# Constant products on TensorE at the opening of the prompt attention in a two-layer decoder step

## The chip, the cores and the metric

The kernel runs on one core of a Trainium2 chip, as a single launch. The metric is the device time of one execution in microseconds (us). Before the change it is 3673.8 us, the median of three runs (3671.69 to 3677.97).

## What is computed

Two layers of a hybrid decoder, for a prompt of 512 tokens and for eight samples of one token each, with a model width of 1024, all in f32. A layer has three parallel token mixers (a recurrence, gated linear attention and a sparse attention called NSA), a merge, an output projection and a feed-forward part. The change touches only the NSA attention of the prompt, which runs once in each layer. Cut to what matters there:

```python
# compressed branch, for every head
p_cmp = masked_softmax(s - sl * dist, c_end <= q_pos);   o_cmp = p_cmp @ vc
# selected branch (all 8 blocks of 64 lie among the 16 that are taken) and window branch
p = masked_softmax(s - sl * dist, dist >= 0);            o_slc, o_win = p @ v
o = gates[..., 0:1] * o_cmp + gates[..., 1:2] * o_slc + gates[..., 2:3] * o_win
```

There are 16 query heads of 64 columns in 4 key/value groups, and `sl * dist` is the ALiBi bias.

## The kernel before, in words

The program is a row of blocks, each with one instruction list per engine, written out by hand and tied by counting semaphores. At the end of a block all engines meet. Within an engine the order is that of the loops below.

The prompt attention is the block at L2009. Its work is cut into 40 groups, `groups`, in the order of 4 query tiles `i` of 128 tokens, 2 halves of the heads `gp`, and 5 groups within each: one of the compressed branch (`br == 0`), two of the selected one and two of the window. So groups 0 to 9 are query tile 0, and groups 0, 5, 10, 15 are compressed ones. For query tile `i` a group of the other two branches sees (i + 1) x 128 keys.

One group goes through the engines like this:
- TensorE, `scores(g)`: products of queries and keys into PSUM banks 0, 1, 6 and 7 (L2030 for a compressed group, L2033 else, four units each of 64 rows).
- VectorE, `biased` (L2158) or `comp_biased` (L2172 to L2178): adds the bias, takes the extreme for the softmax, and counts `sa_read`. ScalarE, `exps` (L2104) or `comp_exps` (L2110): the exponential with its sum.
- VectorE, `roots` (L2198), the reciprocal, and GpSimd (L2239), which scales by reciprocal and gate and counts `sa_p`. For a compressed group VectorE does both (`comp_scale`, L2186 to L2193, counting `sa_r`).
- TensorE, `turn(g, half)`: transposes the probabilities into banks 2 and 3 (L2048 compressed, L2056 else). ScalarE and VectorE, `copy` (L2120 and L2208): copies them to SBUF.
- TensorE, `values(g)`: probabilities by values, summed over the five groups of a (tile, half) in bank 4 or 5 (L2072 compressed, L2078 else). After the fifth, ScalarE's `out(q)` (L2125) copies that bank to `ocT` and counts `sa_o`. With `q = 2 * i + gp` the bank is `4 + q % 2`.

TensorE's list begins with the scores of groups 0 to 2 (`AHEAD = 2`). Then, for each g: the transposes of group g, the values of group g - 1, the scores of group g + 3. VectorE and ScalarE bias and exponentiate group g + 2 around their copies of group g. `con` is the SBUF tensor of constants; its first 128 columns, `ident`, are the unit matrix. `pair` is PSUM, two banks each. SyncE issues one copy from memory to memory in this block (L2013), and no weight.

Of the kernel before, what the change touches and what calls it, by code (L numbers as in the profile page):

```python
# [199 lines left out]
def build(nc, A, O, C):  # L200
# [3 lines left out]
    def sem(name):  # L204
        if name not in sems:
            sems[name] = nc.alloc_semaphore(name)
        return sems[name]

    def sb(name, shape, dt=F32):
        return nc.alloc_sbuf_tensor(name, shape, dt)  # L210

    con = sb("con", [P, NCC])
# [17 lines left out]
    bank = [pair[i // 2][:, i % 2, :] for i in range(8)]  # L230
# [12 lines left out]
    def c(name, rows=P):  # L243
        a, w = CC[name]
        return con[0:rows, a:a + w]

    ident, ones, blk = c("ident"), c("ones"), c("blk")
# [24 lines left out]
    names = list(SLABS)  # L272
    TILES = tiles_of_layer()
    TI = {k: i for i, (k, _) in enumerate(TILES)}
    own_counts = {"act": [0], "dve": [0], "pool": [0]}

# [5 lines left out]
    def slab_view(name):  # L282
        _, _, rt, _, w = SLABS[name]
        i = names.index(name)
        return ring[:, i % NSLOT, 0:rt * w].rearrange("p (k n) -> p k n", k=rt)
# [67 lines left out]
    def wait_proj_bank(pe, key):  # L353

        i = TI[key] - 2
        if key[0] == "fd":
            i = TI[("fd", 0)] - 1 if key[1] < 4 else TI[key] - 4
        if i < 0:
            return
        for e in ("act", "dve"):  # L360
            if key[0] == "fd" or TILES[i][1] == e:
                pe.wait_ge(sem(f"proj_read_{e}"), sum(1 for _, x in TILES[:i + 1] if x == e))
# [220 lines left out]
    with nc.Block() as block:  # L583
        @block.sync
        def _(sp):
            sp.dma_start(con[:, :], C["con"]).then_inc(sem("io_moved"), 16)
            sp.dma_start(lmask_in, C["lmask"]).then_inc(sem("io_moved"), 16)
            sp.dma_start(pages[:, :], A["page_table"].rearrange("(a b) t -> a (b t)", a=1)).then_inc(sem("io_moved"), 16)

            for ct in range(NB // 2):  # L590
                for b2 in range(2):
                    src = A["page_table"][2 * ct + b2].unsqueeze(1).to_broadcast([NPG, 8]).unsqueeze(2)
                    sp.dma_start(pg_in[b2 * 64:b2 * 64 + 64, ct:ct + 1], src,
                                 allow_slow_non_contiguous=True).then_inc(sem("pages_in"), 16)
            sp.dma_start(pg_in[:, NB // 2:], A["page_table"].rearrange("(a b) t -> a (b t)", a=1)
                         .to_broadcast([P, NB * NPG])).then_inc(sem("pages_in"), 16)
            sp.dma_start(xr[:, 0:NT, :], A["x_prompt"][0].rearrange("(t p) n -> p t n", p=P)).then_inc(sem("io_moved"), 16)
            sp.dma_start(xr[0:NB, NT, :], A["x_sample"][:, 0, :]).then_inc(sem("io_moved"), 16)
# [94 lines left out]
    with nc.Fori(0, L) as l:  # L693
# [1282 lines left out]
        groups = []  # L1976
# [6 lines left out]
        def before(size, g):  # L1983
            return sum(size(x) for x in groups[:g])

        def n_units(x):
            return 2 if x[2] == 0 else 4
# [7 lines left out]
        def n_turns(x):  # L1995
            return 2 if x[2] and x[0] >= 2 else 1
# [12 lines left out]
        with nc.Block() as block:  # L2009
# [7 lines left out]
            @block.tensor  # L2017
            def _(pe):
                def scores(g):
                    i, gp, br, pp = groups[g]  # L2020
                    n = (i + 1) * P
                    for u in range(n_units(groups[g])):
                        a = u % 2
                        rows = slice(a * DH, (a + 1) * DH)
                        if g:
                            pe.wait_ge(sem("sa_read"), before(n_units, g - 1) + min(u + 1, n_units(groups[g - 1])))
                        out = bank[S_BANK[u]]
                        if br == 0:
                            for h in range(HPG):
                                last = pe.matmul(out[:, h * NCP:(h + 1) * NCP], NQ[rows, gp * 4 + h, i * P:(i + 1) * P],  # L2030
                                                 KCP[rows, gp, :], start=True, stop=True)
                        else:
                            last = pe.matmul(out[:, 0:n], NQ[rows, gp * 4 + 2 * pp + u // 2, i * P:(i + 1) * P],  # L2033
                                             KTR[br - 1][rows, gp, 0:n], start=True, stop=True)
                        last.then_inc(sem("sa_s"), 1)

                def turn(g, half):
                    i, gp, br, pp = groups[g]
                    packed = n_turns(groups[g]) == 1
                    for a in range(2):  # L2040
                        e = before(n_turns, g) + (0 if packed else half)
                        out = bank[2 + a]
                        if e and (half == 0 or not packed):
                            pe.wait_ge(sem("sa_pt_act" if a == 0 else "sa_pt_dve"), e)
                        if br == 0:
                            pe.wait_ge(sem("sa_r"), g + 1)
                            for h in range(HPG):
                                last = pe.transpose(out[0:NCP, h * P:(h + 1) * P],  # L2048
                                                    SC[:, g % NSL, 0, (a * HPG + h) * NCP:(a * HPG + h + 1) * NCP], ident)
                            last.then_inc(sem("sa_t_act" if a == 0 else "sa_t_dve"), 1)  # L2050
                            continue
                        u = 2 * half + a
                        pe.wait_ge(sem("sa_p"), before(n_soft, g) + u + 1)
                        at = half * (i + 1) if packed else 0
                        for kt in range(i + 1):
                            last = pe.transpose(out[:, (at + kt) * P:(at + kt + 1) * P],  # L2056
                                                SC[:, g % NSL, u, kt * P:(kt + 1) * P], ident)
                        if half == 1 or not packed:
                            last.then_inc(sem("sa_t_act" if a == 0 else "sa_t_dve"), 1)

                def values(g):
                    i, gp, br, pp = groups[g]
                    q = i * 2 + gp
                    out = bank[4 + q % 2]
                    for name in ("sa_pt_act", "sa_pt_dve"):
                        pe.wait_ge(sem(name), before(n_turns, g + 1))
                    if br == 0:
                        if q >= 2:
                            pe.wait_ge(sem("sa_o"), q - 1)
                        for a in range(2):  # L2070
                            h = 2 * gp + a
                            last = pe.matmul(out[a * DH:(a + 1) * DH, :], VCP[0:NCP, h * DH:(h + 1) * DH],  # L2072
                                             PT[g % 2][0:NCP, a, 0:512], start=True, stop=False)
                    else:
                        for kt in range(i + 1):
                            for a in range(2):
                                h = 2 * gp + a
                                last = pe.matmul(out[a * DH:(a + 1) * DH, 256 * pp:256 * pp + 256],  # L2078
                                                 VR[br - 1][:, kt, h * DH:(h + 1) * DH],
                                                 PT[g % 2][:, a, kt * 256:(kt + 1) * 256], start=False,  # L2080
                                                 stop=(br == 2 and pp == 1 and kt == i))
                    last.then_inc(sem("sa_pv"), 1)

                for g in range(AHEAD + 1):
                    scores(g)
                for g in range(NGR + 1):
                    if g < NGR:
                        turn(g, 0)
                        if groups[g][2] and n_turns(groups[g]) == 1:
                            turn(g, 1)  # L2090
                    if g:
                        values(g - 1)
                    if g < NGR and n_turns(groups[g]) == 2:
                        turn(g, 1)
                    if g + AHEAD + 1 < NGR:
                        scores(g + AHEAD + 1)
# [757 lines left out]
```

## Time and profile before

| | |
|---|---|
| median of three runs | 3673.8 us |
| the profiled execution, its own time | 3676.79 us |
| span of its trace, first to last instruction | 3674.8 us |
| mean granted TensorE clock, share of full | 0.955 |
| busy: TensorE products (PE) | 3424.9 us, 93% |
| busy: TensorE weight loads (PEld) | 2647.5 us, 72% |
| busy: VectorE (DVE) | 1851.1 us, 50% |
| busy: ScalarE (ACT) | 780.1 us, 21% |
| busy: GpSimd (POOL) | 327.4 us, 9% |
| prompt attention, layer 0 | about 764 to 940 us of the span |
| prompt attention, layer 1 | about 2584 to 2760 us of the span |

Times in the rows are microseconds from the start of the span, unless they are marked ns. A line such as L2033 is a line of the kernel as it stands before. PEclk is the granted clock of TensorE as a share of full speed: 1.00 is 2.4 GHz, 0.50 is 1.2 GHz. `[1.31 <-DVE arena L2158]` says that the engine stood idle for 1.31 us before the row, and that VectorE's L2158 ended the wait. A row of the timeline merges neighbours of one line; (x8) or x8 counts records. Products are pipelined and their ends are modelled, so an item's cost is better read from its start to the next item's start than from its own duration.

### The profile page before, as it was taken

To read this page: it belongs to the slowest core of one execution; us is meant where nothing else is said; L and a number is where in the kernel's file an instruction comes from. 1 tells how busy PE (TensorE), PEld (TensorE's weight loads), DVE (VectorE), ACT (ScalarE), POOL (GpSimd) and SP (SyncE) were. 2 spreads that over 40 slices of the span, in tenths; PEclk is the share of its full clock that TensorE was granted. 3 is DMA by queue.
4 is the path that set the end of the run, shared out by engine and by line. 5 is a ranking of instruction groups with operands and counts; after the bars stand their busy time and mean duration, and the time that the engine had idled before them with its cause. 6 is when DMAs were issued, how large, how long until landed. Compare 5 with 4: busy or idle time off the path is not lost. (4 is left out here: it accounts for less than half of the span.)

```text
span 3674.8 us, 46680 instructions
## 1 busy us (share of the span) xinstructions
PE 3424.9 (93%) x17688; PEld 2647.5 (72%) x17688; DVE 1851.1 (50%) x3941; ACT 780.1 (21%) x1594; POOL 327.4 (9%) x440
## 2 busy tenths in 40 slices
PE   6999899989879999999979998999898899999999
PEld 5876756655558887888868676566555688878887
DVE  4714634557445544555566156245663455345555
ACT  2322322146300001000033133221562000000000
POOL 0000011024510000000000000210344000000000
PEclk9999998979989999999989999989798999999999
DMA  4121183220532331222132112822206422222131
GB/s 151 34 87 48 51 234 110 77 107 1 184 126 92 92 92 46 92 81 98 41 107 75 69 49 79 223 69 81 104 1 195 147 83 75 86 69 92 58 120 41
DMA packets 217821, 337.08 MB, mean 92 GB/s; under 512 B 56486, under 2 KB 116626, under 8 KB 212858
## 3 DMA queue, kind: packets, MB, share of 16 engines
q1 hardware_dynamic: 198010, 276.27, 23.4%
q0 software_dynamic: 10176, 48.77, 4.0%
q10 hardware_dynamic: 9408, 8.98, 0.7%
q8 instruction: 146, 2.39, 0.3%
q14 instruction: 81, 0.66, 0.1%
HBM read 313.63 MB, written 37.10 MB: 95 GB/s over the span
## 5 line engine op out<-in xcount | busy, mean ns | idle before, releaser
L375 PE MATMUL pair<-hT,ring 128*128 128x260 f32 (+1 forms) x2112 | 486.9, 392 | 7.8 <-ACT obT L1159 5.9
L375 PEld LDWEIGHTS pair<-hT,ring 128*128 128x128 f32 (+1 forms) x2112 | 410.1, 195 | 78.8 <-issue 9.7
L527 DVE TENSOR_TENSOR arena<-arena,pair 128x260 f32<-128x260 f32 x490 | 188.9, 422 | 407.2 <-PE pair L485 406.1
L390 PE MATMUL pair<-ring,hT 128*128 128x512 f32 x640 | 278.7, 593 | 1.0 <-PEq L1403 1.0
L485 PE MATMUL pair<-hT,ring 128*128 128x260 f32 x1088 | 257.9, 391 | 6.3 <-DVE hT L684 3.4
L485 PE MATMUL pair<-hT,arena 128*128 128x260 f32 x1088 | 260.8, 383 | 1.2 <-DVE hT L508 1.2
L485 PE MATMUL pair<-oaT,arena 128*128 128x260 f32 x1056 | 253.6, 382 | 0.0
L485 PEld LDWEIGHTS pair<-hT,ring 128*128 128x128 f32 x1088 | 211.0, 195 | 41.7 <-issue 5.3
L485 PEld LDWEIGHTS pair<-hT,arena 128*128 128x128 f32 x1088 | 206.5, 190 | 33.7 <-issue 2.0
L390 PEld LDWEIGHTS pair<-ring,hT 128*128 128x128 f32 x640 | 120.3, 190 | 146.2 <-issue 145.8
L485 PEld LDWEIGHTS pair<-oaT,arena 128*128 128x128 f32 x1056 | 200.6, 190 | 30.8
L485 PE MATMUL pair<-arena 128*128 128x260 f32 x864 | 207.6, 382 | 0.0
L2239 POOL TENSOR_SCALAR arena<-arena 128x128 f32<-128x128 f32 (+3 forms) x256 | 152.5, 611 | 491.9 <-DVE arena L2198 491.9
L485 PEld LDWEIGHTS pair<-arena 128*128 128x128 f32 x864 | 164.2, 190 | 25.2
L1631 PE MATMUL pair<-arena 128*128 128x512 f32 (+1 forms) x320 | 156.2, 574 | 4.8 <-DVE arena L1763 4.8
L2104 ACT ACTIVATE arena<-arena 128x128 f32<-128x128 f32 (+3 forms) x256 | 141.4, 553 | 63.9 <-DVE arena L2158 62.1
L1008 POOL DMA_DIRECT2D out_p_gla_dram<-arena x8 | 4.6, 577 | 1644.8 <-DVE arena L1328 1644.8
L485 PE MATMUL pair<-arena,ring 128*128 128x260 f32 x608 | 142.4, 382 | 0.0
L485 PE MATMUL pair<-oaT,ring 128*128 128x260 f32 x592 | 140.8, 382 | 0.0
L1616 PEld LDWEIGHTS pair<-con,arena 128*128 128x128 f32 (+1 forms) x640 | 79.6, 152 | 75.8 <-issue 73.8
L2158 DVE CUSTOM_DVE_ANT_0 arena<-pair,con 128x128 f32<-128x128 f32 (+3 forms) x256 | 114.6, 484 | 29.5 <-PE pair L2033 29.4
L485 PEld LDWEIGHTS pair<-arena,ring 128*128 128x128 f32 x608 | 115.5, 190 | 17.7
(420 smaller groups left out, 5189.2 us busy)
## 6 DMA issues: line engine op xcount, KB each, us to landing
ring<-in_w_in_dram SPq DMA_DIRECT2D x38, 2048.0 KB, 8.2
ring<-in_w_ffn_gate_dram SPq DMA_DIRECT2D x10, 2048.0 KB, 7.9
ring<-in_w_ffn_up_dram SPq DMA_DIRECT2D x10, 2048.0 KB, 8.3
ring<-in_w_ffn_down_dram SPq DMA_DIRECT2D x8, 2048.0 KB, 7.8
out_s_win_kv_dram<-in_cache_win_kv_dram SPq DMA_DIRECT2D x2, 8176.0 KB
ring<-in_state_gla_dram SPq DMA_DIRECT2D x8, 1024.0 KB
out_s_gla_dram<-ring SPq DMA_DIRECT2D x16, 512.0 KB
ring<-in_w_in_dram SPq DMA_DIRECT2D x64, 128.0 KB, 3.5
```

The costliest lines, as they stand in the source:

```text
L375: last = pe.matmul(pair[o][0:m, half, 0:HA], lhs(k), rhs[:, k, half * HA:(half + 1) * HA], start=(k == 0), stop=(k == nk - 1))
L390: last = pe.matmul(big[0:rows, 0:w], hT[:, k, tt * P:tt * P + rows], slab[:, k, 0:w], start=(k == 0), stop=(k == KT - 1))
L485: last = pe.matmul(step_bank(q, prod), a[:, k, :], b[:, k, :], start=(k == 0), stop=(k == kh - 1))
L527: dve.tensor_tensor(dst, a, step_bank(q, prod), op).then_inc(sem("st_sums"), 1)
L1008: pool.dma_start(O["p_gla"][l][0, h], ST[:, NT - 1, :]).then_inc(sem("pgla_out"), 16)
L1616: last = pe.transpose(bank[4 + kv][:, g * P:g * P + n], R2[z // 2 % 3][0:n, kv * G + g, :], ident[0:n, 0:n])
L1631: pe.matmul(dst, PH[:, kv, 2 * qt + sp2_, :], src, start=(qt == 0 and sp2_ == 0), stop=(qt == 3 and sp2_ == 1)).then_inc(sem("ct_mm"), 1)
L2104: act.activation(s[:, u, 0:n], s[:, u, 0:n], ACT.Exp, bias=st[:, u:u + 1], scale=-1.0, accum_out=st[:, 4 + u:5 + u]).then_inc(sem("sa_e"), 1)
L2158: dve.tensor_tensor_reduce(out=SC[:, g % NSL, u, 0:n], in0=bank[S_BANK[u]][:, 0:n], in1=dist[:, 384 - i * P:384 - i * P + n], scale=SLOPE[ ...
L2239: pool.tensor_scalar(s, s, stat[:, g % NSL, 4 + u:5 + u], GATES[:, i, k:k + 1], ALU.mult, ALU.mult).then_inc(sem("sa_p"), 1)
```

## The change

A function `busy_work(g, n)` is added to TensorE's list of this block. It multiplies `ident` with the first 512 columns of `con`, n times, into the one of banks 4 and 5 that group g's values don't use; nobody reads the result, and the next compressed group's values overwrite it. For the groups of the second half (q = 1) it waits first until ScalarE has copied bank 4 out (`sa_o`). It is called with 14 products behind the opening scores, and with 2 products ahead of the transposes of groups 1 to 4 and 6 to 9. No other engine's list changes.

```diff
+                def busy_work(g, n):
+
+                    q = groups[g][0] * 2 + groups[g][1]
+                    if q:
+                        pe.wait_ge(sem("sa_o"), q)
+                    for _ in range(n):
+                        pe.matmul(bank[4 + (q + 1) % 2], ident, con[:, 0:512], start=True, stop=True)
+
                 for g in range(AHEAD + 1):
                     scores(g)
+                busy_work(0, 14)
                 for g in range(NGR + 1):
+                    if g < 10 and g % 5:
+                        busy_work(g, 2)
                     if g < NGR:
                         turn(g, 0)
                         if groups[g][2] and n_turns(groups[g]) == 1:
```

TensorE's list at the opening of the block, in layer 0, as the change has it (L2090 is the line of the new product; the other lines stand as before):

```order
L2030 MATMUL pair<-arena 128x32 x8
L2033 MATMUL pair<-arena 128x128 x8
L2090 MATMUL pair<-con 128x512 x14
L2048 MATMUL pair<-con,arena 32x128 x8
L2033 MATMUL pair<-arena 128x128 x4
L2090 MATMUL pair<-con 128x512 x2
L2056 MATMUL pair<-con,arena 128x128 x4
L2072 MATMUL pair<-ring,arena 64x512 x2
```

The rows of L2090 are new, the others stand in the order that they had: the 14 products come between the last of the opening scores and group 0's transposes, and the first two between group 3's scores and group 1's transposes.

The same list at group 6, the first group that waits for `sa_o`, as a piece of the difference:

```order
 L2078 MATMUL pair<-ring,arena 64x256
 L2033 MATMUL pair<-arena 128x128 [waits sa_read] x4
+L2090 MATMUL pair<-con 128x512 [waits sa_o]
+L2090 MATMUL pair<-con 128x512
 L2056 MATMUL pair<-con,arena 128x128 [waits sa_p,sa_pt_act]
 L2056 MATMUL pair<-con,arena 128x128 [waits sa_p,sa_pt_dve]
```

Here the pair comes with a wait of its own, between group 8's scores and group 6's transposes; before, the transposes followed the scores.

## Rows read from the trace of the kernel before

**Rows 1.** Windows: us, busy us of each engine (x), PEclk, DMA share, GB/s.

```profile
764.00:773.80 9.80, 6.45 (x32) 5.29 (x32) 4.80 (x23) 3.52 (x11) 0.00 (x0) 0.50 0.41 161
773.80:795.90 22.10, 21.79 (x101) 13.22 (x100) 10.24 (x53) 10.46 (x43) 8.92 (x20) 0.50 0.50 214
795.90:808.00 12.10, 11.81 (x84) 7.14 (x80) 8.99 (x47) 8.15 (x34) 5.21 (x12) 1.00 0.41 174
808.00:940.00 132.00, 128.68 (x909) 78.39 (x908) 90.82 (x294) 86.31 (x243) 62.13 (x96) 1.00 0.01 1
2593.10:2615.20 22.10, 21.78 (x101) 13.21 (x100) 10.24 (x53) 10.47 (x43) 8.92 (x20) 0.50 0.50 214
2615.20:2627.40 12.20, 11.90 (x84) 7.14 (x80) 9.10 (x47) 8.23 (x34) 5.20 (x12) 1.00 0.40 172
```

**Rows 2.** Timeline, 745 to 800: start, us, engine, line, count, [idle before <-releaser].

```profile
772.19 0.43 DVE L2193 TENSOR_TENSOR arena<-arena 128x256 f32<-128x256 f32 x1
...
772.88 1.00 PE L2033 MATMUL pair<-arena 64*128 64x128 f32 x4 [1.31 <-DVE arena L2158]
...
773.81 1.89 PE L2048 MATMUL pair<-con,arena 128*32 128x128 f32 x8
...
775.74 0.68 DVE L2208 COPY ring<-pair 32x512 f32<-32x512 f32 x1 [1.79 <-PE pair L2048]
...
776.68 1.00 PE L2033 MATMUL pair<-arena 64*128 64x128 f32 x4 [0.24 <-DVE arena L2158]
```

**Rows 3.** Timeline of PE alone, 760 to 830.

```profile
793.55 1.89 PE L2048 MATMUL pair<-con,arena 128*32 128x128 f32 x8
...
797.05 0.66 PE L2056 MATMUL pair<-con,arena 128*128 128x128 f32 x4
797.63 1.07 PE L2072 MATMUL pair<-ring,arena 32*64 32x512 f32 x4
798.64 0.72 PE L2033 MATMUL pair<-arena 64*128 64x128 f32 x8
799.28 0.66 PE L2056 MATMUL pair<-con,arena 128*128 128x128 f32 x4
799.87 0.65 PE L2078 MATMUL pair<-ring,arena 128*64 128x256 f32 x4
800.45 1.55 PE L2030 MATMUL pair<-arena 64*128 64x32 f32 x16
801.93 0.65 PE L2056 MATMUL pair<-con,arena 128*128 128x128 f32 x4
...
806.75 1.40 PE L2033 MATMUL pair<-arena 64*128 64x256 f32 x8
808.08 1.05 PE L2048 MATMUL pair<-con,arena 128*32 128x128 f32 x8
809.06 0.65 PE L2078 MATMUL pair<-ring,arena 128*64 128x256 f32 x4
```

**Rows 4.** Timeline, 745 to 800: the projection before the stage.

```profile
746.65 7.13 PE L390 MATMUL pair<-ring,hT 128*128 128x512 f32 x16
...
747.19 0.19 PEld L390 LDWEIGHTS pair<-ring,hT 128*128 128x128 f32 x1 [0.24 <-issue]
...
747.62 0.19 PEld L390 LDWEIGHTS pair<-ring,hT 128*128 128x128 f32 x1 [0.24 <-issue]
```

**Rows 5.** Timeline of PE: two other starts of dense work, in stretches at half clock.

```profile
643.36 2.10 PE L1830 MATMUL pair<-arena,con 128*128 128x260 f32 x4 [7.32 <-ACT arena L1866]
...
952.80 1.01 PE L2385 MATMUL pair<-con,arena 128*128 128x128 f32 x4 [3.61 <-issue]
```

**Rows 6.** Windows of 1 us, where the clock rises behind those starts.

```profile
649.00:650.00 1.00, 1.00 (x5) 0.82 (x5) 0.00 (x0) 0.00 (x0) 0.00 (x0) 0.94 0.00 0
...
956.00:957.00 1.00, 1.00 (x12) 0.77 (x8) 0.59 (x1) 0.00 (x0) 0.95 (x1) 0.84 0.77 262
```

**Rows 7.** Timeline of ACT, 785 to 812: the copy of a finished output.

```profile
797.19 0.57 ACT L2125 ACTIVATE ocT<-pair 128x512 f32<-128x512 f32 x1
```

## The prediction

> **What bounds the kernel now.** I read the stage windows first, because the change touches one stage only, the prompt attention, once in each layer. In layer 0 the stage starts at about 764 us; until 795.9 the granted clock is 0.50, the lower of TensorE's two levels (1.2 GHz), and from there on it is 1.00 (2.4 GHz) [rows 1]. In the 22.1 us from 773.8 to 795.9 TensorE counts as busy for 21.79 us: it isn't short of work there, it is slow. Layer 1 repeats this to the hundredth, with the same 101 matmul records in 22.10 us [rows 1]. The other engines are busy for less than half of that stretch.
>
> Second, the timeline of the opening: why does TensorE wait, and what is its next work? It waited 1.31 us for VectorE before the last scores (L2033, 772.88), and then began group 0's transposes (L2048) at 773.81 without any wait; their data, the scaled softmax of L2193, had been ready since 772.62 [rows 2]. So the first softmax is over when the place of the new work comes. Third, TensorE's own timeline at full clock. From 797.05 to 801.93 each item starts where the one before it ends: TensorE sets the pace of the groups at full clock too, and has no gaps to fill [rows 3].
>
> **What the change adds.** Nothing is removed. Per layer: 14 products of 512 columns between the last scores of the opening and group 0's transposes, two more ahead of the transposes of groups 1 to 4 and 6 to 9, and a wait for `sa_o` ahead of the last four pairs. TensorE works through its list in order, so what stands behind each item waits: transposes, values of the group before, scores three groups ahead; and behind those VectorE's and ScalarE's copies of the transposes, then the biases and exponentials of the later groups.
>
> A product. The trace counts two records for one product: L2072 stands twice in the program for a group and leaves four records, and L2033's four leave eight [rows 3]. For a record of 128 rows by 512 columns the nearest row is the projection just before the stage, where at full clock the weight loads follow each other by 0.43 us, 747.19 to 747.62 [rows 4]. At half clock I estimate 0.86 us, twice as much; for comparison L2048's eight records take 1.89 us at half clock (793.55) and 1.05 at full (808.08) [rows 3]. The weight load (0.19 us) lies beside the record before it.
>
> *The block of 14*: 28 records, starting at 773.8 at half clock. Bounds: 28 x 0.43 = 12.0 us if the clock were up at once, 28 x 0.86 = 24.1 if it never rose. When does it rise? Two other dense starts show it: L1830 starts at 643.36 and the clock rises about 0.1 us into the window from 649, 5.8 us later; L2385 starts at 952.80 and it rises about 0.3 us into the window from 956, 3.5 us later [rows 5, 6]. I take the middle, 4.6 us: 5.3 records at 0.86, and the other 22.7 at 0.43 = 9.7, together **14.3 us** (13.8 to 14.9 by those two rows). All of it lies on the path, since the transposes behind it were ready. The 3.35 us in which TensorE idled between 764 and 773.8 [rows 1] lie ahead of the block, and it can't use them.
>
> A row that speaks against the change: at 772.62 the transposes had their data, TensorE stood idle until 772.88 for the scores listed ahead of them, and did not start them [rows 2]. The Trainium skill, "TensorE: Matmul & The Clock Gate", section "Step-by-step: what each phase is for", says that MATMULs stay in program order and that only weight loads are pulled ahead. By that rule the block can't step aside for ready work, and the trace agrees over those 0.26 us; if it didn't hold, the sum would be that of the second rival below.
>
> *The stretch from group 0's transposes to group 10's.* Before, it runs from 773.81 to 808.08, 34.3 us [rows 2, 3]. What is it at full clock throughout? I take each item from its start to the next one's [rows 3]:
> 2 x L2048 0.98 = 1.96; 8 turns of L2056 at 0.59 = 4.72; 2 x L2072 1.01 = 2.02; 7 x L2078 0.58 = 4.06; 6 sets of scores L2033 at 0.64 = 3.84; 2 x L2030 1.48 = 2.96; 2 sets of wider scores (806.75 to 808.08) 1.33 = 2.66. Sum 22.2 us.
> The eight pairs add 8 x 2 x 2 x 0.43 = 13.8 us. Nothing hides them, for the items at full clock stand without gaps [rows 3].
> Waits. Behind group 0's transposes the second half of group 3's scores (776.68) waits for VectorE, whose copy began at 775.74, 1.93 us after the transposes [rows 2]. With transposes shorter by 0.84 (1.89 to 1.05) the copy begins 1.09 us after them and the scores 0.94 later, at 2.03; TensorE's own work brings it there after 0.98 + 0.32 = 1.30, so it waits 0.7. The new wait for `sa_o`, ahead of group 6's pair: ScalarE's copy L2125 ended at 797.76, 4.2 us after group 5's L2048 began [rows 3, 7]; with L2048 shorter by 0.84 that is 3.4 us. TensorE gets there after 0.98 + 0.58 + 0.64 = 2.2 us, so it waits 1.2. The three later waits find it done.
> Together 22.2 + 13.8 + 0.7 + 1.2 = **37.9 us**, 3.6 more than before. The clock gives back 34.3 - 22.2 - 1.9 = 10.2 us, and the pairs take 13.8.
>
> *Sum.* 14.3 + 3.6 = 17.9 us in each layer, 35.8 us in both. From 808 on the list is unchanged and at full clock already, and the DMA share there is 0.01 [rows 1], so no transfer runs behind it that the delay would hide: the end of the stage, and of the kernel, moves by the whole. The profiled execution took 3676.8 us (span 3674.8), which gives 3712.6; it lies 3.0 us above the median of the three runs, 3673.8. Against the median: 3709.6, so **3710 us**. With the bounds: the low end per layer is 12.0 + 22.2 + 13.8 - 34.3 = 13.7 (clock up at once, no waits), the high end 14.9 + 22.2 + 13.8 + 4 - 34.3 = 20.6 (waits twice as long), so 3701 to 3715; the three runs shown differ by 6 us.
>
> **The rivals.**
> *The clock rises late.* The sparse mix of the old opening kept TensorE busy for 21.79 of 22.10 us before the clock rose [rows 1], and the block might fare as that mix did. If it rose only 22.1 us into the block: 25.7 records at 0.86 and 2.3 at 0.43, 23.1 us, 8.8 more in each layer: 3727. If it never rose in the stretch: block 24.1, pairs 27.5, and the 12.1 us that were at full clock up to twice as long, some 60 us in each layer: near 3793. Against it: behind both starts of [rows 5] the clock rose within 5.8 us, and L1830 is, like the block, a plain stream of products on 128 rows.
> *The additions are covered* (no change or faster). If group 0's transposes and the later ones had to wait for softmax at full clock, TensorE would only fill waits, and the clock's 10.2 us per layer would be left: 3653. It decides whether the item behind each addition is ready. Were the block alone free, the pairs would still make it 3.6 us worse per layer, 3681; so both must be hidden. Against it: 773.81 began without a wait, with its data ready 1.2 us before [rows 2], and the full clock groups show no gaps [rows 3]. For it: a wait inside a merged row doesn't show as a gap.
> *The pairs are half covered* by such hidden waits: 6.9 us less in each layer, 3696.
>
> **How the numbers follow.** The forecast, with its bounds, has 0.88; the late clock 0.05; pairs half covered or more, but still slower, 0.02; the covered additions 0.05, of which 0.03 faster and 0.02 within the bound. That bound is 0.2%, 7.3 us, about what a measurement of this kernel can tell from no change. Hence faster 0.03, same 0.02, slower 0.95. The range holds the forecast's bounds and the spread of the runs, with some of the late clock: 3700 to 3722.
>
> **What would show it.** Right: the transposes of group 0 start about 14 us later than 773.8; the clock rises 3.5 to 6 us into the new block, some 17 us earlier than before, and stays at 1.00; 37.9 us from group 0's to group 10's transposes; each pair 1.7 us on TensorE between items that had no gap; a wait of about 1 us ahead of group 6's pair; from group 10 on the same durations as before. Wrong: group 0's transposes waiting for something other than the block; a clock of 0.50 behind it; pairs standing in place of idle time; or a stretch behind 808 that is shorter than before by several us.

## The result, and the profile after

The changed kernel takes 3707.8 us (median of four runs, 3706.4 to 3710.1), the kernel before 3673.4 beside it: a ratio of 1.0093 with a 95% interval of 1.0080 to 1.0106, that is 29 to 39 us slower. The forecast was 3710, between 3700 and 3722.

The profiled execution spans 3704.4 us. On its page TensorE's busy share is the same 93% as before, 120 matmul records richer (17688 before):

```profile
span 3704.4 us, 46920 instructions
...
PE 3458.4 (93%) x17808; PEld 2659.9 (72%) x17808; DVE 1851.8 (50%) x3941; ACT 780.5 (21%) x1594; POOL 326.7 (9%) x440
```

By stretches of the opening (us, busy us of each engine with its records, PEclk, DMA share, GB/s), the new block splits in two. It runs for 5.0 us at 0.50 and then 9.6 us at 1.00, during which VectorE, ScalarE and GpSimd do nothing at all; the first ten groups follow at 1.00:

```profile
774.30:779.30 5.00, 5.00 (x7) 2.18 (x7) 0.15 (x1) 0.71 (x4) 1.74 (x4) 0.50 0.48 209
779.30:788.90 9.60, 9.60 (x24) 4.10 (x23) 0.00 (x0) 0.00 (x0) 0.00 (x0) 1.00 0.50 218
788.90:827.40 38.50, 37.25 (x214) 20.98 (x213) 19.65 (x98) 18.49 (x74) 12.12 (x28) 1.00 0.23 96
```

TensorE's timeline of the same place, to set beside [rows 2, 3]. L2090 is the new product, and all lines below it in the file stand 11 further down than before (VectorE's L2158 is L2169 here, ScalarE's output copy L2125 is L2136):

```profile
773.38 1.00 PE L2033 MATMUL pair<-arena 64*128 64x128 f32 x4 [1.31 <-DVE arena L2169]
774.32 14.73 PE L2090 MATMUL pair<-con 128*128 128x512 f32 x28
788.88 1.04 PE L2048 MATMUL pair<-con,arena 128*32 128x128 f32 x8
789.85 0.49 PE L2033 MATMUL pair<-arena 64*128 64x128 f32 x4
790.90 0.70 PE L2033 MATMUL pair<-arena 64*128 64x128 f32 x4 [0.56 <-DVE arena L2169]
791.52 1.98 PE L2090 MATMUL pair<-con 128*128 128x512 f32 x4
793.34 0.60 PE L2056 MATMUL pair<-con,arena 128*128 128x128 f32 x4
793.87 1.07 PE L2072 MATMUL pair<-ring,arena 32*64 32x512 f32 x4
...
808.85 1.16 PE L2033 MATMUL pair<-arena 64*128 64x128 f32 x8
810.70 1.98 PE L2090 MATMUL pair<-con 128*128 128x512 f32 x4 [0.69 <-ACT ocT L2136]
...
827.36 1.05 PE L2048 MATMUL pair<-con,arena 128*32 128x128 f32 x8
```

Group 0's transposes (L2048) start at 788.88, 14.56 us after the block's first record, and group 10's at 827.36, 38.48 us later. Their data, from VectorE's L2204 (L2193 before), was ready at 773.13, ahead of the block. VectorE's copy of the transposes waited for the whole of the block:

```profile
789.96 0.68 DVE L2219 COPY ring<-pair 32x512 f32<-32x512 f32 x1 [15.50 <-PE pair L2048]
```

In layer 1 the block starts at 2607.09 and the two sets of transposes at 2621.75 and 2660.22: 14.66 and 38.47 us. Before it was 34.27 and 34.28 us with no block, so the stage costs 18.8 us more in each layer (14.56 + 38.48 - 34.27). From group 10's transposes to group 35's it takes 106.7 us in both kernels.

### The profile page after: what moved, and what is told of

It is laid out like the page before. It is cut to its first block and busy times, and to the rows that moved or that the text cites. A ratio compares the mean times of both kernels' runs of the same rounds, so it can differ in the third digit from the quotient of the medians.

```text
span 3704.4 us, 46920 instructions
## 1 busy us (share of the span) xinstructions
PE 3458.4 (93%) x17808; PEld 2659.9 (72%) x17808; DVE 1851.8 (50%) x3941; ACT 780.5 (21%) x1594; POOL 326.7 (9%) x440
## 5 line engine op out<-in xcount | busy, mean ns | idle before, releaser
L2169 DVE CUSTOM_DVE_ANT_0 arena<-pair,con 128x128 f32<-128x128 f32 (+3 forms) x256 | 114.4, 484 | 28.3 <-PE pair L2033 28.3
```

Of the source, the lines that this page charges most:

```text
L2169: dve.tensor_tensor_reduce(out=SC[:, g % NSL, u, 0:n], in0=bank[S_BANK[u]][:, 0:n], in1=dist[:, 384 - i * P:384 - i * P + n], scale=SLOPE[ ...
```

## The experiments

Eleven runs followed. The table has for each the median, the ratio to the kernel before as it ran beside it, the time in layer 0 from group 0's to group 10's transposes ("stretch", from their L2048 rows), and what the granted clock did within that stretch.

| run | median us | ratio (95%) | stretch us | at half clock in it |
|---|---|---|---|---|
| before | 3673.4 | 1 | 34.27 | first 22.1 us |
| changed kernel | 3707.8 | 1.0093 (1.0080 to 1.0106) | 38.48 | never |
| e0 before, once more | 3673.5 | one run | 34.27 | first 22.1 us |
| e1 block alone | 3692.9 | 1.0054 (1.0037 to 1.0071) | 30.41 | 3.4 and 6.8 us |
| e2 pairs alone | 3686.2 | 1.0036 (1.0023 to 1.0049) | 41.85 | first 8.4 us |
| e3 block of 4 | 3676.4 | 1.0011 (1.0001 to 1.0021) | 28.59 | 3.4 us |
| e4 in the waits | 3653.7 | 0.9947 (0.9931 to 0.9964) | 27.46 | never |
| e5 in the waits, and ones | 3660.2 | 0.9961 (0.9947 to 0.9975) | 29.59 | never |
| e6 block, early pairs | 3699.8 | 1.0074 (1.0057 to 1.0090) | 32.09 | never |
| e7 block of 4, ones | 3675.2 | 1.0005 (0.9996 to 1.0015) | 29.58 | never |
| e8 as e4 | 3656.7 | 0.9953 (0.9940 to 0.9967) | 27.46 | never |
| e9 before the stage only | 3666.4 | 0.9982 (0.9973 to 0.9991) | 32.89 | first 10.1 us, then 6.8 |
| e10 in the opening only | 3663.1 | 0.9969 (0.9956 to 0.9982) | 28.39 | 3.4 us |

**The kernel before, once more** (no edit). The changed trace ends 29.6 us later than the first trace of before, though its two stages cost 37.6 more.

> The kernel before, once more, for a second profile of it. The stage should repeat: 34.3 us from group 0's to group 10's transposes in both layers, the clock rising 22.1 us behind group 0's. Behind the stage the changed kernel's trace runs 8.0 us less late at the end than the two stages' 37.6 us together. Theory 1: those stretches differ from run to run of one and the same kernel, by where the clock falls and rises in them, so this profile differs there from the first one by 2 us or more in some block. Theory 2: they are fixed, and the changed kernel gains there because of the change; then this profile agrees with the first within 0.5 us in every block behind the stage.

It spans 3671.5 us, 3.3 less than the first profile of the same kernel. Its timeline of TensorE:

```profile
775.91 1.89 PE L2048 MATMUL pair<-con,arena 128*32 128x128 f32 x8
...
810.18 1.05 PE L2048 MATMUL pair<-con,arena 128*32 128x128 f32 x8
```

The stage repeats, 34.27 us. But from group 10's transposes in layer 0 to group 0's in layer 1 (2591.75 here, 2593.12 in the first profile) it takes 1781.6 us, against 1785.0 in the first: 3.5 us apart in one and the same kernel, as theory 1 has it. All the traces kept bear this out: from group 35's transposes in layer 0 to L1830's first product in layer 1 no run has an edit, and it takes from 1540.9 to 1548.0 us; the first profile of the kernel before is the longest, the changed kernel has 1542.5. So of two single traces a difference of some us behind the stage says nothing of the change; the stages' 37.6 lies within the runs' interval of 29 to 39.

**The block alone.**

```diff
-                    if g < 10 and g % 5:
-                        busy_work(g, 2)
```

> The block of 14 products stays, the eight pairs go. Theory 1 (each product costs its place on TensorE, and the block alone raises the clock and the groups hold it): the block takes 14.6 us, group 0's to group 10's transposes 23 to 25 us at a granted clock of 1.00, so 4 to 5 us more than before in each layer, 3673.4 + 8 to 10 = 3681 to 3684. Theory 2 (the pairs are what holds the clock up between the groups): the clock falls to 0.50 again within the first ten groups, the stretch takes 30 us or more, and the time is 3695 or more.

3692.9 lies between the two forecasts, a little under theory 2's, but what happened is theory 2's: the block takes 14.64 us as in the changed kernel, behind it the clock falls twice, and the stretch takes 30.41. The two sets of transposes, and windows of e1, cut where the clock changes:

```profile
790.69 1.04 PE L2048 MATMUL pair<-con,arena 128*32 128x128 f32 x8
...
821.10 1.05 PE L2048 MATMUL pair<-con,arena 128*32 128x128 f32 x8
```

```profile
790.70:794.80 4.10, 3.55 (x25) 2.10 (x23) 2.47 (x15) 2.61 (x11) 0.92 (x3) 1.00 0.59 255
794.80:798.20 3.40, 3.40 (x18) 1.94 (x16) 1.51 (x12) 2.20 (x10) 2.38 (x6) 0.50 0.36 154
798.20:801.60 3.40, 3.15 (x28) 2.35 (x26) 1.59 (x4) 0.62 (x4) 0.18 (x1) 0.99 0.55 236
801.60:808.50 6.90, 6.74 (x32) 3.93 (x34) 4.13 (x24) 4.32 (x16) 3.43 (x8) 0.51 0.45 191
```

Theory 1 left out that the groups alone may not hold the clock. With the pairs it stayed up, and they still lose: the changed kernel's stretch is 8.1 us longer than this one.

**The pairs alone.**

```diff
-                busy_work(0, 14)
```

> The eight pairs stay, the block of 14 goes. Theory 1: the stretch opens at 0.50, so the first pairs take 3.4 us each instead of 1.7, until the clock rises; with 37.9 us of work at full clock and a rise 8 to 22 us behind group 0's transposes the stretch takes 42 to 49 us, 8 to 15 us more than before in each layer, 3689 to 3703. Theory 2 (only a long dense block raises the clock): it stays at 0.50 through the first ten groups, the stretch takes 60 us or more, and the time is above 3725.

3686.2, a little below the range of theory 1. The first pair runs at half clock, 3.6 us from its start to the next item:

```profile
773.96 1.89 PE L2048 MATMUL pair<-con,arena 128*32 128x128 f32 x8
...
777.76 3.78 PE L2090 MATMUL pair<-con 128*128 128x512 f32 x4
781.34 1.06 PE L2056 MATMUL pair<-con,arena 128*128 128x128 f32 x4
...
815.81 1.05 PE L2048 MATMUL pair<-con,arena 128*32 128x128 f32 x8
```

The clock rises at 782.3, 4.6 us behind the pair's start and 8.4 behind group 0's transposes, and stays up. The kernel before has the same list without the pair and rose 22.1 us behind those transposes. So two products bring the rise forward; fourteen aren't needed.

**A block of 4.**

```diff
-                busy_work(0, 14)
+                busy_work(0, 4)
...
-                    if g < 10 and g % 5:
-                        busy_work(g, 2)
```

> A block of 4 products instead of 14, no pairs. The changed kernel's trace shows the clock rising 5.0 and 5.2 us into the block. Theory 1: the 8 records take about 6 us (5.8 of them at 0.86, the rest at 0.43), the clock is up behind them and stays, and the stretch takes 23 to 25 us: 3 to 5 us less than before in each layer, 3663 to 3667, faster than the kernel before. Theory 2 (a short block does not raise the clock, or the clock falls again behind it): the stretch stays near 34 us at 0.50, the block adds 6.9, and the time is 3685 to 3688.

The block takes 6.03 us as expected, but the stretch 28.59 instead of 23 to 25, and the sum with the block, 34.6, is about what the stretch took before: 3676.4, 0.1% above the kernel before (the interval is 0.01 to 0.21%), with a wide spread (3668 to 3683). One fall of 3.4 us costs only part of the 3.6 to 5.6 us that are missing. Where the rest is, e4 shows.

**The products in the waits.**

In the block before the stage, TensorE's list, behind the transposes `turn(q - 3 - KT)`:

```diff
+                    if q - 3 - KT >= NKV - 4:
+                        pe.wait_ge(sem("kq_ms"), KT)
+                        for _ in range((2, 1, 1, 2)[q - 3 - KT - (NKV - 4)]):
+                            pe.matmul(bank[6], ident, con[:, 0:512], start=True, stop=True)
```

In the stage, `busy_work` as in the change, but called here alone:

```diff
                 for g in range(AHEAD + 1):
                     scores(g)
+                    if g < AHEAD:
+                        busy_work(0, 1)
```

> The same product in places where TensorE waits anyway: 2, 1, 1 and 2 behind the last four transposes of the block before the stage (into bank 6), and one each behind the scores of groups 0 and 1; no block of 14, no pairs. Theory 1 (a product costs only what it delays, so in waits it is free, and it keeps the clock from falling at 758): the clock is at 1.00 through the opening, group 0's transposes begin about 1.5 us earlier, and the stretch to group 10's takes 24 to 29 us (the block of 4 gave 28.6, with one fall of 3.4 us): 7 to 11 us less than before in each layer, 3650 to 3659. Theory 2 (eight scattered products do not hold the clock): 0.50 from about 758 on as before, each product 1.7 us and some of it on the path, the stretch 34 us, 3674 to 3682.

3653.7, 0.5% faster than the kernel before. The clock doesn't fall at 758 and is at 1.00 all the way. TensorE's timeline, where L1855 and L2094 are the new products, L2037 the scores, L2060 the transposes and L2052 those of compressed groups:

```profile
759.31 1.02 PE L1855 MATMUL pair<-con 128*128 128x512 f32 x2
761.06 0.44 PE L1842 MATMUL pair<-con,ocT 128*128 128x128 f32 x2 [0.73 <-DVE ocT L1950]
...
766.97 1.12 PE L2094 MATMUL pair<-con 128*128 128x512 f32 x2
...
772.54 1.05 PE L2052 MATMUL pair<-con,arena 128*32 128x128 f32 x8
773.52 0.49 PE L2037 MATMUL pair<-arena 64*128 64x128 f32 x4
774.56 0.70 PE L2037 MATMUL pair<-arena 64*128 64x128 f32 x4 [0.55 <-DVE arena L2172]
775.19 0.65 PE L2060 MATMUL pair<-con,arena 128*128 128x128 f32 x4
...
781.24 0.48 PE L2037 MATMUL pair<-arena 64*128 64x128 f32 x2
782.13 0.71 PE L2037 MATMUL pair<-arena 64*128 64x128 f32 x6 [0.41 <-DVE arena L2192]
782.86 0.73 PE L2060 MATMUL pair<-con,arena 128*128 128x128 f32 x2
783.79 0.76 PE L2060 MATMUL pair<-con,arena 128*128 128x128 f32 x2 [0.20 <-POOL arena L2253]
784.47 0.65 PE L2082 MATMUL pair<-ring,arena 128*64 128x256 f32 x4
785.06 1.32 PE L2037 MATMUL pair<-arena 64*128 64x128 f32 x8
786.31 1.05 PE L2052 MATMUL pair<-con,arena 128*32 128x128 f32 x8
...
787.87 1.16 PE L2037 MATMUL pair<-arena 64*128 64x128 f32 x8
788.96 0.66 PE L2060 MATMUL pair<-con,arena 128*128 128x128 f32 x4
...
800.00 1.05 PE L2052 MATMUL pair<-con,arena 128*32 128x128 f32 x8
```

The product at 759.31 still leaves an idle of 0.73 us ahead of the transposes at 761.06: it cost nothing. And the stretch, at full clock throughout and with no product in it, takes 27.46 us, not the prediction's 22.2. Look for the rest in the scores and transposes: the scores at 773.52 take 1.67 us to the next item, those at 781.24 1.62, at 785.06 1.25 and at 787.87 1.09, all for 0.64 of work, and the transposes at 782.86 take 1.61 for 0.59. That is 4.1 us of waits in five items, of which the rows at 774.56, 782.13 and 783.79 show only 0.55 + 0.41 + 0.20 as idle; the rest stands inside rows that count as busy, for TensorE's busy time is 25.65 of the 27.46 us. The last 1.1 us stand in two more items, the wide scores at 795.01 (1.95 to the next item, priced at 1.33) and the transposes at 796.96 (1.12 for 0.59). At full clock TensorE waits for softmax after all.

**The same with one product ahead of groups 1 to 4.**

```diff
                 for g in range(NGR + 1):
+                    if 0 < g < 5:
+                        busy_work(g, 1)
```

> As the run with products in the waits, and one product ahead of the transposes of groups 1 to 4. Theory 1: if the clock falls between the first groups in the other run, as it did behind the blocks of 14 and 4 without pairs, it stays at 1.00 here; the four products cost up to 3.4 us, the stretch takes 25 to 28 us, and the two runs differ by less than 5 us. Theory 2 (the singles do not change the clock): the stretch is 3 us or more longer than in the other run.

Neither fits whole: 3660.2, 6.5 us more than e4, and a stretch 2.13 us longer in each layer. The clock was at 1.00 without the ones here, so they only cost, though 2.1 of their 3.4 us, not all; what the two stretches leave of the 6.5 us isn't explained.

**The block and the pairs of groups 1 to 4.**

```diff
-                    if g < 10 and g % 5:
+                    if 0 < g < 5:
```

> The changed kernel without the pairs of groups 6 to 9 (and so without the wait for the finished output). Theory 1 (each late pair stands on the path, and by then the clock holds without it, as it did from group 5 on in the kernel before): group 0's to 5's transposes take 18.4 us as in the changed kernel, group 5's to 10's 14 to 14.5 instead of 20.1; 5.6 to 6.1 us less in each layer, 3695 to 3697. Theory 2 (the late pairs hold the clock too): it falls to 0.50 behind group 5, 5's to 10's take 17 us or more, 3701 or more.

3699.8 is above theory 1's 3695 to 3697, but the trace agrees with it, 18.4 and 13.7 us, both at 1.00. The late pairs and their wait cost 20.1 - 13.7 = 6.4 us in each layer and buy nothing within the stretch. The sum agrees too: the block 14.59 and the stretch 32.09 against 34.27 are 12.4 us more in each layer, and 3674.2 + 24.8 is 3699. The forecast had subtracted from the changed kernel's median, which lies some us below its own two stages' sum.

**The block of 4 and the ones.**

```diff
-                busy_work(0, 14)
+                busy_work(0, 4)
...
-                    if g < 10 and g % 5:
-                        busy_work(g, 2)
+                    if 0 < g < 5:
+                        busy_work(g, 1)
```

> A block of 4 and one product ahead of the transposes of groups 1 to 4. Theory 1: the block takes 6.0 us as in the run with the block of 4, the clock stays at 1.00 behind it, and the stretch takes 26 to 28.5 us (22.2 of work, 3.4 of products, waits): 0 to 2.3 us less than before in each layer, 3668 to 3673, and a narrower spread of the runs than the block of 4 alone (15 us). Theory 2 (one product is too little to hold the clock): it falls as with the block of 4 alone, the stretch is 30 us or more, 3677 to 3685.

The clock stays up, as theory 1 has it, but the stretch takes 29.58: the forecast again left out the waits. 3675.2, the same as before, with a spread of 6.6 us instead of 15. This run and e5 also show that the block ahead doesn't change the waits of the stretch: with the same ones at full clock, group 0's to group 5's transposes take 15.89 us here, behind a block of 4, and 15.90 in e5 without any block. So e4's 27.46 is taken below for the stretch at full clock without pairs, whatever stands ahead of it.

**The faster one again, and its two halves.** e8 is e4 unchanged; e9 leaves out the two products in the opening, e10 the six before the stage.

> The run with products in the waits once more, with more rounds. It should repeat: 3651 to 3657, 0.5 to 0.6% faster than before. The first profile had the clock at 1.00 through the whole stage and 27.46 us from group 0's to group 10's transposes; that is 5.2 us more than the 22.2 of work which the prediction counted at full clock. If those 5.2 us are waits for softmax, they are in this profile again; if a fall of the clock sometimes comes on top, as behind the block of 14 alone (30.4) and the block of 4 alone (28.6), it shows here as a stretch of 28 to 31.

> Only the six products behind the last transposes of the block before the stage; none in the opening. Theory 1 (a start at full clock is what counts, and the opening's own work holds it): as with all eight, 3651 to 3658, the stretch 27 to 31 us. Theory 2 (the opening is too sparse to hold the clock without the two products): it falls between 765 and 775, the stretch opens at 0.50, 30 us or more, and the time is 3662 to 3675.

> Only the two products behind the scores of groups 0 and 1. The clock has fallen at about 758 as in the kernel before, so each takes 1.7 us, of which about 1 us lies in waits: group 0's transposes begin 0.5 to 1.5 us later. Theory 1 (two products do not raise the clock): it rises some 20 us behind group 0's transposes as before, the stretch stays at 33 to 35 us, 3674 to 3678. Theory 2 (they bring the rise forward): the stretch is 31 us or less, 3668 or less.

e8 repeats: 3656.7, a stretch of 27.46 at 1.00. In both halves theory 2 held. In e9 the clock falls in the opening, at 769.5, and again later; in e10 it is down at first and rises at 774.8, before group 0's transposes, where in the kernel before it rose 22.1 us behind them:

```profile
756.00:769.50 13.50, 10.01 (x72) 5.24 (x66) 8.31 (x27) 5.32 (x17) 0.00 (x0) 1.00 0.33 119
769.50:783.20 13.70, 12.13 (x55) 6.83 (x52) 7.02 (x42) 7.65 (x35) 5.20 (x12) 0.50 0.52 224
```

```profile
764.00:774.80 10.80, 7.50 (x30) 4.87 (x30) 4.38 (x16) 3.58 (x10) 0.00 (x0) 0.50 0.33 123
774.80:788.40 13.60, 12.01 (x85) 7.48 (x84) 9.67 (x51) 8.60 (x38) 7.10 (x16) 1.00 0.54 231
788.40:791.80 3.40, 3.40 (x19) 2.06 (x19) 1.95 (x12) 1.94 (x10) 0.64 (x2) 0.50 0.37 156
```

Its timeline of TensorE, with the first scores (L2029), the first of the two products (L2089) and group 0's transposes (L2047):

```profile
767.67 2.76 PE L2029 MATMUL pair<-arena 64*128 64x32 f32 x16 [2.21 <-PEq L1802]
770.36 2.07 PE L2089 MATMUL pair<-con 128*128 128x512 f32 x2
...
776.50 1.05 PE L2047 MATMUL pair<-con,arena 128*32 128x128 f32 x8
```

The transposes start 8.83 us behind the first scores, against 8.87 in the kernel before (from the row below to 773.81): even at half clock the two products lie in waits.

```profile
764.94 2.76 PE L2030 MATMUL pair<-arena 64*128 64x32 f32 x16 [2.21 <-PEq L1802]
```

They bring nearly all that a raised clock can bring in the stretch, 28.39 us against e4's 27.46; the six before the stage add an opening at full clock.

## Why the prediction was right, and where it was not

*The block: right.* 14.3 us forecast, 14.56 and 14.66 measured. The clock rose 5.0 and 5.1 us into it; the prediction took 4.6. Group 0's transposes began at the block's end, and VectorE's and ScalarE's first copies stood still for it. The order rule that the prediction cited from the Trainium skill ("TensorE: Matmul & The Clock Gate", section "Step-by-step: what each phase is for") says the same, and the trace now agrees over the whole block: the transposes had their data 1.2 us before the block's first record and began behind its last.

*The stretch: right in its sum, 37.9 forecast, 38.47 measured, and wrong in its split.* The step that failed is "The clock gives back 34.3 - 22.2 - 1.9 = 10.2 us, and the pairs take 13.8", with "Nothing hides them, for the items at full clock stand without gaps". At full clock without pairs the stretch takes 27.46 us (e4, e8). So the clock gives back 34.27 - 27.46 = 6.8, the pairs take 38.48 - 27.46 = 11.0, and the waits are 27.46 - 22.2 = 5.2 us without pairs and 38.48 - 22.2 - 13.8 = 2.5 with them: 2.8 of the pairs' 13.8 us lie in waits. The two errors, 3.4 and 2.8, nearly cancel, because both are the same waits: the pairs fill over half of them, and what is left, 2.5, is near the 1.9 that the prediction had. It did not argue this, so that its sum came out is luck. Two prices were a little off besides: a pair took 1.82 us to the transposes behind it, which then took 0.53 instead of 0.59, so 14.1 us for the eight; and the wide scores' 1.33 held a wait, for at 822.04 in the changed kernel they took 1.07.

The cause was the choice of rows: [rows 3] run from 797.05 to 801.93, where the items do stand gapless, and the prediction took that as the rule for all ten groups. The same trace spoke against it in the rows behind these. From 801.93 to 808.08 it took 6.15 us, at full clock, for items that cost 5.0 at the prediction's own prices; the wide scores at 803.10 take 1.94 to the next item and the transposes at 805.04 take 1.13:

```profile
803.10 0.70 PE L2033 MATMUL pair<-arena 64*128 64x256 f32 x2
803.99 1.13 PE L2033 MATMUL pair<-arena 64*128 64x256 f32 x6 [0.19 <-DVE arena L2178]
805.04 1.19 PE L2056 MATMUL pair<-con,arena 128*128 128x128 f32 x4
806.17 0.65 PE L2078 MATMUL pair<-ring,arena 128*64 128x256 f32 x4
```

*The waits that it named: right in kind and near in size.* 0.7 us behind group 0's transposes: the scores from 789.85 took 1.67 us to the next item for 0.64 of work, so 1.0, of which 0.56 shows as idle. 1.2 for `sa_o`: the scores from 808.85 took 1.85 to the pair, so 1.2, of which 0.69 shows as idle. It put the waits between the other items at nothing; in e4, without pairs, they are 4.2 of the 5.2 us.

*What it did not see: what the pairs do for the clock.* From the 1.00 behind 795.9 [rows 1] it took for granted that the groups hold the clock. In the kernel before the clock was up only from group 5 on, and there it held. Without pairs or ones the clock fell within the first ten groups in e1, e3, e9 and e10, and did not in e4 and e8; with them it did not fall once it was up (changed kernel, e2, e5, e6, e7). Against e1 the pairs are worth 11.0 - 8.1 = 3 us of clock, and cost 11.

*The sum.* 17.9 us for each layer forecast, 18.8 measured; 3709.6 against 3707.8. The rivals: the clock did not rise late; the pairs were covered by a fifth, not by half. The additions were not covered as the change places them. Where they are covered (e4), the time is 3653.7 and 3656.7, close to the 3653 which that rival was given, for another split: in each layer 6.8 us from the stretch and 2.0 ahead of it (from L1830's first product to group 0's transposes it takes 128.5 us against 130.5), 17.6 in both, where the medians differ by 20.5 and 16.6.

What stays open: why the clock falls in e1 and e3 and not in e4 and e8, although TensorE's list is the same from group 0's transposes on. In each of the four traces both layers agree, so it isn't chance in one layer; what decides it, these profiles don't tell.

## What to carry to other kernels

Work that only keeps TensorE busy cost nearly its full time here wherever ready work stood behind it; look for the place where the engine waits anyway, and measure how little is enough. Here 14 products cost 14.6 us and had raised the clock after 5.0, two in waits raised it nearly as well, and eight in waits made the kernel 0.5% faster instead of 0.9% slower. And count the waits of a stage over all its items, start to start, rather than from a few gapless rows: a busy row hides them.

## What the runs showed of the hardware that I had not expected

The rise is regular. In the changed kernel, e1, e3, e6 and e7, in both layers, the granted clock went up 5.0 to 5.1 us behind the block's first record. In all ten cases the clock had fallen 15.3 to 15.5 us ahead of the block, so this is one placement seen ten times; with the first product 9.2 us behind the fall (e10) it rose 4.4 and 4.5 us after that product, with 19.2 (e2) 4.6 and 4.8. The kernel before, meanwhile, kept 0.50 for 22.1 us behind group 0's transposes, through a stretch in which TensorE counted as busy for 21.79 of 22.10 us [rows 1], and for 21.77 of 22.10 in the second profile. And it takes little: the two products of e10 brought the rise from 22.1 us behind group 0's transposes to 1.7 us ahead of them.
